# Attention gate of a two-layer decoder trunk: one silu over a head pair's z tiles in place of bound, exponential, logarithm, exponential and product

## The chip, the cores and the metric

The kernel runs on the 8 cores of one Trainium2 chip, one sequence of the batch on each core, with the same program. The metric is the device time of the slowest core in microseconds (us), the median of the runs.

## The reference, cut to what matters

Layer A is a gated short convolution. Layer B is stick-breaking attention over 16 heads of 64, which work here as 8 pairs; then its output is gated by silu(z), where q and z come from one projection:

```python
def stick_breaking_layer(x, c, k, v, mod_w, mod_b, norm_g, w_qz, w_out):
    ...
    proj = h @ w_qz
    q, z = jnp.split(proj, 2, axis=-1)
    o = stick_breaking_attention(split_heads(q), k, v)
    ...
    o = o * jax.nn.silu(z)
    return x + gate[:, None, :] * (o @ w_out)
```

x has 2048 positions of 1024 features for each of 8 sequences; the layers are followed by a final RMS norm.

## The kernel before, in words

Features lie on the 128 partitions and positions along the free dimension, in four tiles of 512 (`TT`). One core does one sequence in three parts.

**First part** (up to about 430 us). The modulation is reduced on VectorE while its weights stream in (L898), then 32 steps of layer A: four projections of 8 matmuls each (L655), evictions on ScalarE (L804 to L814; L806 is a silu) and VectorE, the output projection (L562). Norms use a logarithm and an exponential (L777, L779). At its end, `plan.front` runs the 16 projections of head pair 0 and the last tile's output projection and norm.

**Attention** (about 430 to 1100 us). 160 units: a unit is a head pair jh, a query tile qt of 512 and a block b of 256 keys. A chain is all blocks of one (jh, qt), from the last to the first, 2 qt + 2 of them, so a pair has 20 units. A chain's first unit has only 256 query columns. Pairs 0 to 5 run one after the other; pairs 6 and 7 are mixed: chains (6,0) (6,1) (7,0) (7,1) (6,2) (7,2) (6,3) (7,3). The engines' programs are one loop over s, a software pipeline written out by hand:

- ScalarE in step s: L862 exponential of the running sum of unit s (`Pb`), L867 logarithm for unit s+1 in `DLb`, the plan's first and early parts, L877 exponential of the scores of unit s+4 (`Xb`, 2048 elements a partition, 1024 in a chain's first unit), then the plan's second and main parts.
- TensorE in step s: the parts first and early, L684 (waits for L862 of s), L692 (the sum of unit s+1, waits for L867), second part, L706 (attention times v of unit s-1), main part (here start the projections), L723 and in units on the diagonal L729 (scores of unit s+5, wait for L877 of s+4).
- VectorE in step s: L1089 (bound, unit s+3), L1093 (sum, s+2), first and early parts, L1100 (s+3), L1105 (product of unit s with L862's result), second and main parts, L1111 (s+3), and at a chain's end L1117: attention output times gate, into the gate's place.

**The plan.** `Plan` puts small tasks into the steps' parts. The next pair's weights are prepared (`prep`: bias matmuls L605 and L610, and 16 scalings of weights on VectorE, L956) and its k, q, v and z are projected for each of four tiles. All projections share one PSUM bank, so that a projection starts when the one before it has been evicted: k on VectorE (L973), q on ScalarE (L830), v on VectorE (L980), z on VectorE (L963). A queue is worked off one banked task a step: `start` takes the head in the main part, and `advance` puts the next step of a task in flight into the next first or second part. `ensure` pulls tasks forward that a unit needs. For a steady pair, counted in its 20 units from 0: units 0 to 16 start a task of the next pair each (k, q, v, z, k, q, v, z, prep, k, q, v, z, k, q, v, z); unit 17 has only the load of weights (on GpSimd's queue), and 18 and 19 have none. In numbers of s, pair 0's units are 0 to 19, pair 1's 20 to 39 and so on; z of pair 1's last tile is projected in step 11, of pairs 2 to 6 in steps 36, 56, 76, 96, 116, and of pair 7's tiles 1 and 3 in steps 123 and 132.

**The gate of a tile** has six steps (`z` tasks): 0 projection (L617); 1 VectorE adds the bias and bounds from below at `ZMIN` (L963, to fp32 `zb`); 2, 3 and 4 ScalarE: exp(-z) (L834), ln(1 + .) (L837), exp(- .) (L840), all in fp32 `ez`; 5 VectorE: `zb * ez` to bf16 `zg` (L967). `zb` and `ez` are one tile each.

```python
e.tensor_scalar(out=zb, in0=bank(t), scalar1=bias3[:, buf, 3:4], scalar2=ZMIN, op0=ALU.add, op1=ALU.max)   # L963
e.activation(out=ez, in_=zb, func=AF.Exp, scale=-1.0)            # L834
e.activation(out=ez, in_=ez, func=AF.Ln, bias=1.0, scale=1.0)    # L837
e.activation(out=ez, in_=ez, func=AF.Exp, scale=-1.0)            # L840
e.tensor_tensor(out=gate(t.jh, t.tt), in0=zb, in1=ez, op=ALU.mult)  # L967
```

**The last part**: output projection of the four tiles (L568), squares, the final norm and the output's DMA, of which three tiles run inside the loop.

## Time and profile before

| | us |
|---|---|
| median of 3 runs | 1136.89 |
| lowest, highest run | 1136.68, 1140.08 |
| profiled execution: span of its slowest core (1) | 1136.3 |
| spans of the 8 cores in it | 1126.1 to 1136.3 |
| busy in the span: TensorE, VectorE, ScalarE | 968.2, 903.7, 780.4 |

The page gives no time of the profiled execution beside its span, and the span is 0.6 us under the median of the runs. In the rows below, a time is in us from the span's start unless it is said to be ns; PE is TensorE, DVE VectorE, ACT ScalarE, and L12 is line 12 of the kernel before. An instruction's start and duration overlap a little with the next one's of its engine. "[1.50 <-X L5]" says that the engine sat idle for 1.50 us and that X's instruction of line 5 ended it.

### The profile page before, as it was taken

The page shows a single profiled execution, that of the slowest core. Times are in us where ns is not written, and L with a number is a line of the kernel's source. Part 1 is how long each engine was busy: PE and PEld are TensorE (multiplying, and loading weights), DVE is VectorE, ACT ScalarE, POOL GpSimd, SP SyncE. Part 2 cuts the span into 40 slices and gives each one's busy share as a digit, 9 for nine tenths or more (in the row PEclk, how much of TensorE's full clock was granted, in tenths as well). Part 3 has the DMA queues.
Part 4 walks back from the last instruction along what each step waited for, and adds up shares of the span by engine and source line. Part 5 has one row for each costly group of instructions (what it writes and reads, how often), then busy time and mean ns, then how long its engine had stood idle before and what let it go on. Part 6 is the DMA issues. An engine that isn't in the chain of part 4 may idle for free.

```text
span 1136.3 us, 19272 instructions; the slowest of 8 cores (1126.1 to 1136.3 us)
## 1 busy us (share of the span) xinstructions
PE 968.2 (85%) x6112; PEld 408.5 (36%) x6112; DVE 903.7 (80%) x1531; ACT 780.4 (69%) x935; POOL 99.9 (9%) x111
## 2 busy tenths in 40 slices
PE   0379979899899877888998988989989999888886
PEld 0035434334344444323333433433334334332222
DVE  0553778788556555999999999999999999978886
ACT  0225414326545326899999999998999998976783
POOL 0023201111165000000000000000000000000000
PEclk9989989989999989999999999999999999999998
DMA  8979973565040012020001020020020020102013
GB/s 207 223 180 173 233 229 121 160 193 158 0 75 1 1 19 38 1 38 1 2 3 36 2 35 4 1 38 1 2 38 1 1 39 1 20 1 75 35 40 148
DMA packets 27490, 73.13 MB, mean 64 GB/s; under 512 B 2176, under 2 KB 2176, under 8 KB 27392
## 3 DMA queue, kind: packets, MB, share of 16 engines
q1 hardware_dynamic: 19904, 48.83, 13.6%
q0 software_dynamic: 7488, 23.07, 11.7%
q8 instruction: 52, 0.85, 0.3%
q14 instruction: 46, 0.38, 0.1%
HBM read 84.47 MB, written 8.39 MB: 82 GB/s over the span
## 4 chain that ended last, share of the span: by engine, by line
PE 48%; ACT 17%; DVE 13%; issue 13%; DMA 8%; DVEq 0%; ACTq 0%; SPq 0%
PE ps L655 11%; PE ps L617 8%; DMA xT_sb<-modT 5%; ACT scratch_sb L877 5%; PE ps L562 4%; PE ps L692 4%; PE ps L568 4%; PE ps L626 4%; ACT scratch_sb L867 4%; PE ps L723 3%; ACT scratch_sb L862 3%; DMA xn_sb<-modT 3%; PE ps L706 3%; PE ps L729 2%; PE ps L684 2%
## 5 line engine op out<-in xcount | busy, mean ns | idle before, releaser
L877 ACT ACTIVATE scratch_sb<-ps 128x2048 bf16<-128x2048 f32 (+1 forms) x160 | 274.1, 1713 | 52.1 <-PE ps L729 27.8
L617 PE MATMUL ps<-xn_sb,wch_sb 128*128 128x512 bf16 x768 | 185.1, 385 | 20.9 <-DVE scratch_sb L980 6.4
L1105 DVE TENSOR_TENSOR scratch_sb<-scratch_sb 128x2048 bf16<-128x2048 bf16 (+1 forms) x160 | 178.0, 1113 | 4.0 <-ACT scratch_sb L862 3.7
L655 PE MATMUL ps<-xn_sb,scratch_sb 128*128 128x512 bf16 x768 | 176.4, 380 | 0.0
L867 ACT ACTIVATE scratch_sb<-scratch_sb 128x1024 bf16<-128x1024 bf16 (+1 forms) x160 | 157.6, 985 | 0.0
L862 ACT ACTIVATE scratch_sb<-ps 128x1024 bf16<-128x1024 f32 (+1 forms) x160 | 151.2, 945 | 9.0 <-PE ps L692 9.0
L1089 DVE TENSOR_SCALAR scratch_sb<-scratch_sb 128x2048 bf16<-128x2048 bf16 (+1 forms) x160 | 101.7, 635 | 34.4 <-ACT scratch_sb L877 34.3
L617 PEld LDWEIGHTS ps<-xn_sb,wch_sb 128*128 128x128 bf16 x768 | 69.2, 98 | 123.7 <-issue 55.3
L692 PE MATMUL ps<-scratch_sb,cst_sb 128*128 128x512 bf16 (+1 forms) x320 | 89.5, 361 | 24.4 <-ACT scratch_sb L867 23.6
L655 PEld LDWEIGHTS ps<-xn_sb,scratch_sb 128*128 128x128 bf16 x768 | 74.8, 98 | 89.2 <-issue 1.8
L723 PE MATMUL ps<-scratch_sb 64*128 64x512 bf16 (+1 forms) x640 | 90.7, 361 | 15.1 <-ACT scratch_sb L877 15.1
L1111 DVE TENSOR_TENSOR scratch_sb<-scratch_sb 128x1024 bf16<-128x1024 bf16 (+1 forms) x160 | 101.0, 631 | 0.3
L1093 DVE TENSOR_TENSOR scratch_sb<-scratch_sb 128x1024 bf16<-128x1024 bf16 (+1 forms) x160 | 101.0, 632 | 0.1
L706 PE MATMUL ps<-scratch_sb 128*64 128x512 bf16 (+1 forms) x640 | 94.1, 374 | 0.0
L655 PE MATMUL ps<-xn_sb,wch_sb 128*128 128x512 bf16 x256 | 66.2, 414 | 16.4 <-DVE xn_sb L920 15.8
L684 PE MATMUL ps<-scratch_sb,cst_sb 128*128 128x512 bf16 (+1 forms) x256 | 70.4, 357 | 10.2 <-ACT scratch_sb L862 10.1
L806 ACT ACTIVATE scratch_sb<-ps,scratch_sb 128x512 f32<-128x512 f32 x32 | 22.0, 688 | 73.1 <-PE ps L655 73.0
L898 DVE SCALAR_TENSOR_TENSOR xn_sb<-xn_sb,scratch_sb 128x1024 f32<-128x1024 f32 x40 | 51.5, 1300 | 19.5 <-DMA xn_sb<-modT 19.5
L457 POOL TENSOR_TENSOR scratch_sb<-scratch_sb 128x512 f32<-128x512 f32 x32 | 45.7, 1428 | 238.6 <-ACT scratch_sb L814 238.6
L768 ACT ACTIVATE scratch_sb<-xT_sb 128x512 bf16<-128x512 f32 x64 | 35.4, 619 | 43.6 <-DMA xT_sb<-xT 23.2
L1100 DVE TENSOR_SCALAR scratch_sb<-scratch_sb 128x1024 bf16<-128x1024 bf16 (+1 forms) x160 | 62.8, 392 | 0.1
L626 PE MATMUL ps<-wch_sb,xn_sb 128*128 128x128 bf16 x1024 | 62.7, 219 | 0.0
(92 smaller groups left out, 1166.8 us busy)
## 6 DMA issues: line engine op xcount, KB each, us to landing
xn_sb<-modT SPq DMA_DIRECT2D x40, 512.0 KB, 4.3
xT_sb<-modT SPq DMA_DIRECT2D x24, 512.0 KB, 14.0
wch_sb<-wB POOLq DMA_DIRECT2D x16, 512.0 KB, 6.5
xT_sb<-xT SPq DMA_DIRECT2D x3, 2048.0 KB, 28.0
scratch_sb<-wA POOLq DMA_DIRECT2D x12, 512.0 KB, 13.7
outT<-xT_sb SPq DMA_DIRECT2D x3, 2048.0 KB, 7.2
wch_sb<-wA POOLq DMA_DIRECT2D x4, 512.0 KB, 11.8
xT_sb<-xT POOLq DMA_DIRECT2D x4, 512.0 KB, 5.7
```

The costliest lines, as they stand in the source:

```text
L617: m = e.matmul(bank(t), lhsT=wch[:, buf, kc, g * 128:(g + 1) * 128], rhs=xn[:, t.tt, kc, :], start=(kc == 0), stop=(kc == 7))
L626: m = e.matmul(bank(t)[:, ii * 128:(ii + 1) * 128], lhsT=xn[:, t.tt, kc, k0:k0 + 255:2], rhs=wch[:, buf, kc, 128:256], start=(kc == 0), st ...
L655: i = e.matmul(ps[:, (4 * k + gi) % 6, :], lhsT=WCH(j)[:, kc, g * 128:(g + 1) * 128], rhs=xn[:, tt, kc, :], start=(kc == 0), stop=(kc == 7))
L692: i = e.matmul(ps[:, 4 + hh, c0_of(u):TT], lhsT=U, rhs=DLb[:, u % NL, hh, c0_of(u):TT], start=first(u), stop=True, skip_group_check=True)
L706: i = e.matmul(ps[hs, 6, c0_of(u):TT], lhsT=Vt[:, jh % 2, 2 * b + par, hs], rhs=Xb[:, u % NX, par, hh, c0_of(u):TT], start=first(u) and pa ...
L723: i = e.matmul(ps[:, 2 * par + hh, c0_of(u):TT], lhsT=kT[hs, jh % 2, k0:k0 + 255:2], rhs=qT[hs, jh % 2, qt * TT + c0_of(u):(qt + 1) * TT], ...
L862: e.activation(out=Pb[:, u % 2, :, c0:TT], in_=ps[:, 4:6, c0:TT], func=AF.Exp, scale=-1.0).then_inc(s_P, 1)
L867: e.activation(out=DLb[:, u % NL, :, c0:TT], in_=DLb[:, u % NL, :, c0:TT], func=AF.Ln, bias=1.0, scale=1.0).then_inc(s_L, 1)
L877: e.activation(out=Xb[:, u % NX, :, :, c0:TT].rearrange("p a b c -> p (a b) c"), in_=ps[:, 0:4, c0:TT], func=AF.Exp, scale=0.125).then_inc ...
L1089: e.tensor_scalar(out=X, in0=X, scalar1=EMAX, scalar2=None, op0=ALU.min).then_inc(s_min, 1)
L1093: e.tensor_tensor(out=DLb[:, v % NL, :, c0_of(v):TT], in0=Xv[:, 1], in1=Xv[:, 0], op=ALU.add).then_inc(s_D, 1)
L1105: e.tensor_tensor(out=Xs, in0=Xs, in1=Pb[:, s % 2, None, :, c0s:TT].to_broadcast([128, 2, 2, TT - c0s]), op=ALU.mult).then_inc(s_A, 1)
```

## The change

The bound, the three ScalarE operations of a tile and the product go. VectorE adds the bias and keeps z of two tiles as fp32 (`z32pair`): in a new buffer `zz` of two tiles, which takes the room of `ez` and `zb`, or for tiles 0 and 1 of pairs 0 to 6 in the still unused gate rows of the next pair. A new task `silu` runs once all z tiles that it covers are there (`SILUS`): for pairs 0 to 6 one task over four tiles, two activations of 1024 elements a partition; for pair 7 two tasks over two tiles, one activation each. It has no bank, is queued behind z of its last tile, and runs on ScalarE. In the part ahead of the attention loop it starts in step 22 of 24. `z` tasks have two steps instead of six. The waits of L1117 count silu activations.

```diff
--- before.py
+++ after.py
@@ -44,10 +44,12 @@
     return [(no, c) for no, k0 in SQUARES.items() for c in {0: (0, 1, 2, 3), 1: (4, 5, 6, 7)}.get(k - k0, ())]
 
 
+SILUS = {jh: {3: 0} if jh < 7 else {1: 0, 3: 2} for jh in range(8)}
+SILU_COUNT = lambda jh, tt: 2 * jh + tt // 2 + 1
+
 EMAX = 2.0 ** 31
 WO_STEPS, OUTS_EARLY = 3, 9
 
-ZMIN = -60.0
 BIG = 2.0 ** 30
 
 
@@ -66,7 +68,6 @@
     **{("prep", i): ["fold"] * 2 for i in range(2, 10)},
     ("k", 0): ["pj"], ("q", 0): ["pj"], ("v", 0): ["pj"], ("z", 0): ["pj"],
     ("k", 1): ["kev"], ("q", 1): ["qev"], ("v", 1): ["vev"], ("z", 1): ["zb"],
-    ("z", 2): ["ez"], ("z", 3): ["zl"], ("z", 4): ["zs"], ("z", 5): ["zg"],
     ("out", 0): ["out"], ("out", 1): ["xb"],
     ("sq", 0): ["sq"] * 3, ("sq", 1): ["sq"] * 3, ("sq", 2): ["sq"] * 2,
     ("fin", 0): ["st"] * 8, ("fin", 1): ["ln", "rst"], ("fin", 2): ["fx"] * 3, ("fin", 3): ["fx"] * 3, ("fin", 4): ["fx"] * 2,
@@ -121,7 +122,7 @@
                 need.append(("v", jh, b // 2))
                 self.chain_of[s - 1] = chain
                 if b == 0:
-                    need.append(("z", jh, qt))
+                    need.append(("silu", jh, min(t for t in SILUS[jh] if t >= qt)))
             if s + 5 < n:
                 jh, qt, b = units[s + 5]
                 need += [("k", jh, b // 2), ("q", jh, qt)]
@@ -160,7 +161,10 @@
         for i, (kind, tt) in enumerate(order):
             if jh == 7:
                 ready = 116 if kind != "v" else 122
-            self.add(ready, Task(kind, jh, tt, nsteps=6 if kind == "z" else 2, after=[self.task[("prep", jh, 0)]] if i == 0 else ()))
+            self.add(ready, Task(kind, jh, tt, nsteps=2, after=[self.task[("prep", jh, 0)]] if i == 0 else ()))
+            if kind == "z" and tt in SILUS[jh]:
+                zs = [self.task[("z", jh, t)] for t in range(SILUS[jh][tt], tt + 1)]
+                self.add(ready, Task("silu", jh, tt, jo=SILUS[jh][tt], bank=False, after=zs))
             if i == 7 and 0 < jh < 7:
                 self.add(ready, Task("prep", jh + 1, nsteps=10))
         if jh + 2 < 8:
@@ -179,8 +183,9 @@
         after.bankno, after.bank_free = 6, ("b3", 2)
         for i in range(2):
             self.step(after, i, self.front_after)
-        tasks = [t for _, t in self.queue if t.kind in "kqvz"]
-        self.queue = [e for e in self.queue if e[1] not in tasks]
+        tasks = [t for _, t in self.queue if t.kind in ("k", "q", "v", "z")]
+        silu = self.task[("silu", 0, 3)]
+        self.queue = [e for e in self.queue if e[1] not in tasks and e[1] is not silu]
         sums = [Task("sum", 0, 3, jo, nsteps=4, bank=False) for jo in range(8)]
         norm = Task("norm", 0, 3, nsteps=3, bank=False)
         freed = {}
@@ -189,6 +194,7 @@
         for i in range(8):
             begin[i].append(sums[i])
         begin[11].append(norm)
+        begin[22] = [silu]
         for i in range(24):
             self.advance(self.front)
             for t in begin.get(i, ()):
@@ -197,7 +203,8 @@
                     t.bankno = (128 + p) % 6
                     t.bank_free = ("gemm", 128 + p - 6) if p < 6 else (FREED_BY[tasks[p - 6].kind], tasks[p - 6].at[FREED_BY[tasks[p - 6].kind]])
                 self.step(t, 0, self.front)
-                self.inflight.append([t, 1])
+                if not t.done:
+                    self.inflight.append([t, 1])
             if 4 <= i < 20 and i % 2 == 0:
                 self.step(after, i // 2, self.front)
         assert not self.inflight and after.done
@@ -321,8 +328,7 @@
 
         vbias = cb_([2, 128], F32)
         bias3 = cb_([2, 4], F32)
-        ez = cb_([1, TT], F32)[:, 0, :]
-        zb = cb_([1, TT], F32)[:, 0, :]
+        zz = cb_([2, TT], F32)
         Xb = cb_([NX, 2, 2, TT], BF16)
         DLb = cb_([NL, 2, TT], BF16)
 
@@ -385,7 +391,7 @@
         s_silc, s_sq, s_ln, s_rst = sem("s_silc"), sem("s_sq"), sem("s_ln"), sem("s_rst")
         s_csb, s_sz, s_bs, s_acc, s_halo, s_carry = (sem("s_" + k) for k in ("csb", "sz", "bs", "acc", "halo", "carry"))
         s_E, s_L, s_P = sem("s_E"), sem("s_L"), sem("s_P")
-        s_qev, s_ez, s_zb, s_zl, s_zs = sem("s_qev"), sem("s_ez"), sem("s_zb"), sem("s_zl"), sem("s_zs")
+        s_qev, s_zb = sem("s_qev"), sem("s_zb")
 
         s_red, s_mod, s_der, s_nA, s_nB = sem("s_red"), sem("s_mod"), sem("s_der"), sem("s_nA"), sem("s_nB")
         s_zero, s_b4 = sem("s_zero"), sem("s_b4")
@@ -408,6 +414,15 @@
         last = lambda u: units[u][2] == 0
         masked = lambda u: units[u][2] >= 2 * units[u][1]
         gate = lambda jh, qt: zg[:, jh, tl(qt)]
+
+        def z32pair(jh, t0):
+
+            if jh == 7 or t0 == 2:
+                return zz
+            return zg[:, jh + 1, :].bitcast(F32).rearrange("p (a b) -> p a b", a=2)
+
+        z32 = lambda jh, tt: z32pair(jh, tt // 2 * 2)[:, tt % 2, :]
+        z32_free = lambda jh, tt: 2 * jh + tt // 2 if jh == 7 else 2 * jh if tt >= 2 else 0
         BG = ps[:, 7, :]
         bank = lambda t: ps[:, t.bankno, :]
 
@@ -829,15 +844,11 @@
                             w.wait_ge(s_qk, 20 * (t.jh - 1))
                         e.activation(out=qT[:, buf, tl(t.tt)], in_=bank(t), func=AF.Identity, bias=bias3[:, buf, 2:3],
                                      scale=1.0).then_inc(s_qev, 1)
-                    elif t.kind == "z" and i == 2:
-                        w.wait_ge(s_zb, t.at["zb"])
-                        e.activation(out=ez, in_=zb, func=AF.Exp, scale=-1.0).then_inc(s_ez, 1)
-                    elif t.kind == "z" and i == 3:
-                        w.wait_ge(s_ez, t.at["ez"])
-                        e.activation(out=ez, in_=ez, func=AF.Ln, bias=1.0, scale=1.0).then_inc(s_zl, 1)
-                    elif t.kind == "z" and i == 4:
-                        w.wait_ge(s_zl, t.at["zl"])
-                        e.activation(out=ez, in_=ez, func=AF.Exp, scale=-1.0).then_inc(s_zs, 1)
+                    elif t.kind == "silu":
+                        w.wait_ge(s_zb, 4 * t.jh + t.tt + 1)
+                        for t0 in range(t.jo, t.tt + 1, 2):
+                            e.activation(out=zg[:, t.jh, t0 * TT:(t0 + 2) * TT].rearrange("p (a b) -> p a b", a=2), in_=z32pair(t.jh, t0),
+                                         func=AF.Silu).then_inc(s_zg, 1)
                     elif t.kind == "sum" and i == 2:
                         squares(7, [t.jo], sq)
                     elif t.kind == "norm" and i == 0:
@@ -958,13 +969,9 @@
                     elif t.kind == "z" and i == 1:
                         w.wait_ge(s_pj, t.at["pj"])
                         w.wait_ge(s_b3, 2 * t.jh + 1)
-                        if t.at["zb"] > 1:
-                            w.wait_ge(s_zg, t.at["zb"] - 1)
-                        e.tensor_scalar(out=zb, in0=bank(t), scalar1=bias3[:, buf, 3:4], scalar2=ZMIN, op0=ALU.add, op1=ALU.max).then_inc(s_zb, 1)
-                    elif t.kind == "z" and i == 5:
-                        w.wait_ge(s_zb, t.at["zb"])
-                        w.wait_ge(s_zs, t.at["zs"])
-                        e.tensor_tensor(out=gate(t.jh, t.tt), in0=zb, in1=ez, op=ALU.mult).then_inc(s_zg, 1)
+                        if z32_free(t.jh, t.tt) > 0:
+                            w.wait_ge(s_zg, z32_free(t.jh, t.tt))
+                        e.tensor_scalar(out=z32(t.jh, t.tt), in0=bank(t), scalar1=bias3[:, buf, 3:4], scalar2=None, op0=ALU.add).then_inc(s_zb, 1)
                     elif t.kind == "k" and i == 1:
                         w.wait_ge(s_pj, t.at["pj"])
                         w.wait_ge(s_b3, 2 * t.jh + 1)
@@ -1113,7 +1120,7 @@
                 if 0 <= u < n and last(u):
                     jh, qt, b = units[u]
                     w.wait_ge(s_av, u + 1)
-                    w.wait_ge(s_zg, 4 * jh + qt + 1)
+                    w.wait_ge(s_zg, SILU_COUNT(jh, qt))
                     e.tensor_tensor(out=gate(jh, qt), in0=ps[:, 6, :], in1=gate(jh, qt), op=ALU.mult).then_inc(s_oz, 1)
 
             for jo in range(8):
```

## Rows read from the trace of the kernel before

**Rows 1.** The page: its first line.

```profile
span 1136.3 us, 19272 instructions; the slowest of 8 cores (1126.1 to 1136.3 us)
```

**Rows 2.** Stretches: PE, PEld, DVE, ACT, POOL busy (instructions), PEclk, DMA share, GB/s.

```profile
647.00:727.00 80.00, 72.57 (x532) 29.79 (x528) 76.67 (x139) 75.25 (x77) 1.11 (x2) 1.00 0.08 14
```

**Rows 3.** Waits of TensorE, 672 to 752, last row 692 to 752: us, times, longest.

```profile
PE ps L692 <- ACT scratch_sb L867: 3.1, 7, 0.9
PE ps L723 <- ACT scratch_sb L877: 1.8, 3, 0.8
PE ps L617 <- DVE scratch_sb L963: 1.1, 1, 1.1
PE ps L617 <- DVE scratch_sb L980: 0.9, 1, 0.9
PE ps L684 <- ACT scratch_sb L862: 0.5, 1, 0.5
...
PE ps L692 <- ACT scratch_sb L867: 1.4, 4, 0.5
```

**Rows 4.** Timeline of ScalarE in unit 17 of a pair: start, us, instruction.

```profile
755.71 1.88 ACT L877 ACTIVATE scratch_sb<-ps 128x2048 bf16<-128x2048 f32 x1 [1.47 <-PE ps L729]
757.49 0.62 ACT L834 ACTIVATE scratch_sb<-scratch_sb 128x512 f32<-128x512 f32 x1
758.01 1.02 ACT L862 ACTIVATE scratch_sb<-ps 128x1024 bf16<-128x1024 f32 x1
```

**Rows 5.** Groups of VectorE instructions, 567 to 807: the product of the gate.

```profile
L967 DVE TENSOR_TENSOR scratch_sb<-scratch_sb 128x512 bf16<-128x512 f32 x12 | 8.2, 684 | 0.0
```

**Rows 6.** Timeline of ScalarE at one of the 14 table loads.

```profile
195.65 0.69 ACT L814 ACTIVATE scratch_sb<-ps,scratch_sb 128x512 f32<-128x512 f32 x1 [2.33 <-PE ps L655]
196.36 1.28 ACT L777 ACT_TABLE_LOAD   x1
197.65 0.60 ACT L777 ACTIVATE scratch_sb<-ps 128x512 f32<-128x512 f32 x1
```

**Rows 7.** Groups of ScalarE instructions: the silu of the conditioning vector.

```profile
L782 ACT ACTIVATE scratch_sb<-scratch_sb 128x1024 f32<-128x1024 f32 x1 | 1.1, 1056 | 0.0
```

**Rows 8.** Timeline of TensorE behind unit 17 of another pair.

```profile
679.13 0.59 PE L684 MATMUL ps<-scratch_sb,cst_sb 128*128 128x512 bf16 x2 [0.49 <-ACT scratch_sb L862]
```

**Rows 9.** Waits of TensorE, 443 to 497 (pair 0 up to unit 12).

```profile
PE ps L692 <- ACT scratch_sb L867: 3.7, 6, 1.4
```

**Rows 10.** ScalarE's idle times in the mixed pairs; waits of TensorE, 917 to 982.

```profile
925.64 1.88 ACT L877 ACTIVATE scratch_sb<-ps 128x2048 bf16<-128x2048 f32 x1 [0.40 <-PE ps L729]
949.63 1.88 ACT L877 ACTIVATE scratch_sb<-ps 128x2048 bf16<-128x2048 f32 x1 [0.90 <-PE ps L729]
...
PE ps L692 <- ACT scratch_sb L867: 2.5, 5, 0.8
```

**Rows 11.** Timeline of ScalarE ahead of the attention loop.

```profile
429.76 0.63 ACT L834 ACTIVATE scratch_sb<-scratch_sb 128x512 f32<-128x512 f32 x1 [3.75 <-DVE scratch_sb L963]
...
433.06 1.02 ACT L877 ACTIVATE scratch_sb<-ps 128x1024 bf16<-128x1024 f32 x1 [0.93 <-PE ps L729]
```

**Rows 12.** A gap of TensorE, and stretches with the granted clock, columns as in rows 2.

```profile
1100.58 1.01 PE L684 MATMUL ps<-scratch_sb,cst_sb 128*128 128x512 bf16 x2 [3.12 <-ACT scratch_sb L862]
...
1100.00:1103.00 3.00, 2.42 (x8) 0.46 (x8) 2.90 (x5) 3.00 (x6) 0.00 (x0) 0.59 0.00 0
768.00:771.00 3.00, 3.00 (x14) 0.89 (x12) 1.89 (x3) 1.75 (x3) 0.00 (x0) 0.76 0.00 0
```

**Rows 13.** The chain that ended last: the same unit in three pairs, start, us.

```profile
649.77 1.89 ACT scratch_sb L877
...
729.81 1.89 ACT scratch_sb L877
...
811.08 1.89 ACT scratch_sb L877
```

## The prediction

> **What bounds the kernel now.** The page comes first: the slowest core spans 1136.3 us [rows 1], so the profiled execution stands 0.6 us under the median of the runs, 1136.89. The work that the change touches is in the attention stage. The view of stretches shows one steady head pair, 80 us for 20 units: TensorE busy 72.6, VectorE 76.7, ScalarE 75.3 [rows 2]. No engine is full; the three are chained tightly, and each loses a few us to the others. So I don't ask which engine is busiest but where TensorE, which every unit passes twice, stands still. The waits of TensorE over one pair (672 to 752) add up to 3.1 + 1.8 + 1.1 + 0.9 + 0.5 = 7.4 us [rows 3], which with 72.6 busy gives the 80. Of these, the last row of the group says that from 692 to 752 ScalarE accounts for only 1.4 us; VectorE's two waits, 1.1 and 0.9, lie there too. The other 4.0 us lie in 672 to 692.
>
> That place can be read in the plan. A pair's 16 projections and one preparation go one to a unit, and run out after unit 16 of 20. In units 17 to 19 TensorE has attention work alone, VectorE no eviction and no folding, and ScalarE keeps all it had: it runs from 755.71 with no gap to the next pair (its beginning: [rows 4]) and decides when each unit ends. Before that, units 0 to 16 are TensorE's, with small waits.
>
> **What the change removes.** For each of 32 z tiles three operations of ScalarE. One lasts 0.62 us, but as neighbours overlap the next starts 0.52 later (757.49 to 758.01) [rows 4]: 1.56 us for a tile, 6.2 for a pair. VectorE loses the product, 684 ns each, twelve in three pairs [rows 5]; it moves the next by about 0.60, 2.4 us for a pair. VectorE's add from PSUM stays, without the bound and with the same shape; I cost that at nothing, in either direction below 0.1 us a tile. TensorE's work, the projections' order and the banks stay, as a bank is freed by the same eviction as before.
>
> **What it adds.** Silu is not in the table that serves exponential and logarithm: in the first stage each change of function shows a table load of 1.28 us. It starts at 196.36 when the activation of 195.65 has ended at 196.34, and the next starts at 197.65 when it is over [rows 6]: nothing overlaps it, and it comes behind the wait. A silu of 1024 fp32 elements lasts 1056 ns [rows 7], about 0.96 up to the next. The plan has nine groups: pairs 0 to 6 one each of two silus, pair 7 two of one silu. A group costs 1.28 + 0.96 + 1.06 + 1.28 = 4.6 us, or 3.6 with one silu. In sum ScalarE even gains: 32 x 1.56 = 50 us less, 7 x 4.6 + 2 x 3.6 = 39 more. But what was spread over twelve places of a pair comes as one block, and the block's place decides. The Trainium skill (ScalarE: Activation LUTs, What ACT_TABLE_LOAD costs) puts a change of table at 2.66 us, a drain of 1.38 after the load; rows 6 leave no room for that drain, so by this trace a switch is 1.28. By the page's figure the nine groups would be about 25 us dearer than in my sum.
>
> **Where the block falls.** z of the last tile is projected in unit 16 and evicted in the first part of unit 17; the silus go to the main part of unit 17, on ScalarE behind that unit's score exponential (L877) and ahead of the next unit's L862. So it stands at the start of the three units where ScalarE decides alone. Now L862 follows L877's start by 758.01 - 755.71 = 2.30 us [rows 4]. Then it follows by 1.88 (the load waits out the whole exponential) + 4.6 = 6.49: 4.19 later. What is queued behind it on ScalarE is the chain L862, L867, and TensorE's L684 and L692 wait for these, VectorE's L1105 too. Two removed operations, 0.52 each, still follow in units 18 and 19. The stretch gets 4.19 - 1.04 = **3.15 us longer**, and nothing there hides it: TensorE has already caught up, as its wait of 0.49 for L862 at 679.13 shows [rows 8]. That wait becomes 0.49 + 4.19 = 4.7 us.
>
> **What units 0 to 16 give back.** At most TensorE's waits there: 1.4 marked as ScalarE's, all of them near z operations; by the starts of the matmuls some waits are 0.1 to 0.2 us longer than marked, and I put ScalarE's share at 1.4 to 2.2. Of VectorE's two, the 0.9 shrinks by the 0.6 of one product ahead of it; the 1.1 stays, since VectorE works without a pause between the two evictions and no product lies between them. So 2.0 to 3.0 us, I take 2.6 (the starts are the better measure). Net **+0.55 for each of pairs 1 to 4**, +2.2.
>
> **The other pairs.** Pair 0 has more to win: ScalarE's waits marked L867 alone are 3.7 us before its block [rows 9]; with 0.6 from VectorE I take 4.4 less, 3.15 more: -1.3. From unit 117 on, pairs 6 and 7 are mixed and projections fill every unit. The block of pair 6 costs 4.19 less the 0.4 that ScalarE idles at 925.64; its pair's own gain is 2.6: +1.2. Pair 7's blocks of 3.6 cost 4.19 - 0.96 = 3.23 each, the first less the idle 0.9 at 949.63, the second less 1.04 as its units hold no projection: 2.3 + 2.2. TensorE's waits for L867 from 917 to 982 are 2.5 [rows 10], and go: +2.0. Ahead of the attention loop, the group of pair 0 takes 4.6 us from 429.76 where now 433.06 begins the first exponential [rows 11]: 1.3 at most, 0 at least, as ScalarE idles 0.93 there and TensorE still projects for pair 1; I take 0, and pay 1.3 if that cover is gone. Sum: +2.2 - 1.3 + 1.2 + 2.0 = **+4.1 us**.
>
> **The clock.** After TensorE stood still for 3.12 us at 1097 the granted clock was 0.59 in the next 3 us, that is, mostly the lower level of 1.2 GHz instead of 2.4 [rows 12]. After the load of weights and inputs there are six gaps over 2.55 us in the trace, and half clock follows each; one of 2.52 was not followed. The blocks make eight gaps of 3.5 to 4.7. At present one of the pairs 1 to 4 has such a fall at its end (0.76 from 768 to 771), and pair 0 has one. Its cost can be read: L877 of the same unit starts at 649.77, 729.81 and 811.08; a period is 80.04 without and 81.27 with the fall [rows 13], 1.2 us. Eight falls of 1.2 less the two of now: **+7.2 us**. Sum 4.1 + 7.2 = 11.3; on the median, 1136.9 + 11.3 = **1148 us**.
>
> **The rivals.** The forecast, block paid in full and clock falling after most blocks, has a chance of 0.50 and its own range 1142 to 1155.
> - *The clock stays up* (0.13): For it: four of the five steady pairs of a core end without a fall, though ScalarE decides there now too. Against: rows 12. Then 1136.9 + 4.1 = 1141.
> - *Faster, as the queues absorb the block* (0.16): the place is unit 17. If VectorE and TensorE still hold work from unit 16 when the block begins, ScalarE's 4.2 us overlap it. The blocks' delays add up to 5 x 3.15 + 3.8 + 2.3 + 2.2 = 24 us; if half is hidden, the gaps are short, the clock stays, and the time is 1141 - 12 = 1129. It decides from about a quarter hidden. For it: VectorE is busy 76.7 of 80, ahead of both. Against: L862's wait at 679.13 stands right behind unit 17.
> - *The gains of units 0 to 16 don't come* (0.12), as VectorE becomes the bound with its folds: without the 5 x 2.6, 4.4 and 2.5 that I counted, at most 20 more, 1168; with half, 1158.
> - *The change doesn't load tables* (0.05): if one set served all three functions, 18 x 1.28 = 23 us less: 1125. The first stage, where silu and logarithm change sets each time, speaks against it.
> - *A switch costs more than its load* (0.04): if ScalarE pauses another 1.4 us for each of 18 loads, 25 us more: 1173. Rows 6 speak against it. The skill's page above states such a drain.
>
> **Numbers.** A measurement of this kernel tells about 0.3% from no change, 3.4 us. Under 1133.5 lie most of the absorbed block and the missing loads: 0.18. Within, a third of the case with the clock up and the edges: 0.12. Slower: 0.70. The range of 8 in 10 reaches from 1130, in the middle of the absorbed case, to 1160, over half of the lost gains.
>
> **What would show it.** ScalarE's busy time in a steady pair falls from 75.3 to about 73.5, VectorE's to about 74. Eighteen more table loads of 1.28 us. TensorE has one wait for L862 of over 4 us in a pair, after which the granted clock falls to half; its waits elsewhere in the pair fall to about 1. A period grows from 80.04 to 81.8. The forecast is wrong if the wait behind the silus is under 3 us (absorbed), if the clock stays at 1.00 in units 18 to 0 (then near 1141), or if a period is under 80.

## The result, and the profile after

The change made the kernel slower: the ratio to the kernel before is 1.0147 (95% interval 1.012 to 1.0174), that is 16.7 us on a median of 1136.8 for the kernel before over six runs. The profiled run of the change took 1153.2 us. Executions in which one die shows a lower clock and a longer time, as both kernels have them now and then (three of the change's six, at 1233 to 1268 us, and cores 0 to 3 of the profiled run of e4 below), are in no comparison here.

The page of the kernel after, first line and busy times:

```profile
span 1151.7 us, 19016 instructions; the slowest of 8 cores (1144.5 to 1151.7 us)
...
PE 975.1 (85%) x6112; PEld 410.7 (36%) x6112; DVE 884.6 (77%) x1499; ACT 772.3 (67%) x873; POOL 100.8 (9%) x111
```

Its lines are shifted: L862 is now L873, L867 is L878, L877 is L888, L684 is L699, L692 is L707, L617 is L632, L706 is L721, L723 is L738, L729 is L744, VectorE's L963 is L974 and L980 is L987. The groups of ScalarE by form show what was added (with one more load at L888):

```profile
L850 ACT ACTIVATE scratch_sb<-scratch_sb 128x1024 bf16<-128x1024 f32 x16 | 16.1, 1049 | 0.1
L850 ACT ACT_TABLE_LOAD x9 | 11.5, 1283 | 3.8 <-DVE scratch_sb L974 3.7
L873 ACT ACT_TABLE_LOAD x8 | 10.3, 1283 | 0.1
```

So the loads came, eighteen more. The place of the block, timeline of ScalarE in unit 17 of a steady pair (the place of [rows 4]):

```profile
756.09 1.88 ACT L888 ACTIVATE scratch_sb<-ps 128x2048 bf16<-128x2048 f32 x1 [1.45 <-PE ps L744]
757.99 1.28 ACT L850 ACT_TABLE_LOAD   x1
759.28 2.00 ACT L850 ACTIVATE scratch_sb<-scratch_sb 128x1024 bf16<-128x1024 f32 x2
761.30 1.28 ACT L873 ACT_TABLE_LOAD   x1
762.59 1.02 ACT L873 ACTIVATE scratch_sb<-ps 128x1024 bf16<-128x1024 f32 x1
```

The next chain operation follows the exponential by 762.59 - 756.09 = 6.50 us. What TensorE sees of it (timeline of TensorE, the place of [rows 8]), then two later rows of the same pair:

```profile
763.76 1.01 PE L699 MATMUL ps<-scratch_sb,cst_sb 128*128 128x512 bf16 x2 [4.71 <-ACT scratch_sb L873]
764.71 1.01 PE L707 MATMUL ps<-scratch_sb,cst_sb 128*128 128x512 bf16 x2
...
819.12 1.89 PE L632 MATMUL ps<-xn_sb,wch_sb 128*128 128x512 bf16 x8 [0.64 <-DVE scratch_sb L987]
...
823.90 1.89 PE L632 MATMUL ps<-xn_sb,wch_sb 128*128 128x512 bf16 x8 [1.05 <-DVE scratch_sb L974]
```

The pairs of matmuls behind the gap take 1.01 us where they took 0.59 [rows 8]: half clock. The stretches of the same core agree (columns as in [rows 2]; the third from the right is the granted clock):

```profile
759.00:842.00 83.00, 73.78 (x529) 30.16 (x528) 74.37 (x136) 74.31 (x69) 1.06 (x2) 0.96 0.08 14
762.00:765.00 3.00, 1.24 (x3) 0.27 (x4) 1.28 (x2) 2.99 (x4) 0.00 (x0) 0.50 0.17 34
765.00:768.00 3.00, 3.00 (x13) 0.63 (x12) 2.78 (x5) 2.02 (x3) 0.00 (x0) 0.52 0.00 0
768.00:771.00 3.00, 1.60 (x14) 0.53 (x11) 1.10 (x3) 2.52 (x3) 0.00 (x0) 1.00 0.00 0
```

And the waits of TensorE, 759 to 842, which answer to [rows 3]:

```profile
PE ps L699 <- ACT scratch_sb L873: 4.7, 1, 4.7
PE ps L738 <- ACT scratch_sb L888: 2.2, 2, 1.4
PE ps L632 <- DVE scratch_sb L974: 1.0, 1, 1.0
PE ps L632 <- DVE scratch_sb L987: 0.6, 1, 0.6
PE ps L707 <- ACT scratch_sb L878: 0.5, 1, 0.5
```

Of the seven small waits for L867 one is left, and one wait of 4.7 us has come. In units 1 to 16 (779 to 836) TensorE waits for VectorE alone, 1.0 + 0.6 us; the rest stands in the units around the block.

**A finer measure.** The part ahead of the attention stage ends at another time on each core and in each run (423 to 433 us before), which blurs differences of a few us. So I compare the time from the first to the last start of the score exponential, 160 of them, which one line of the trace gives. The kernel before and after, both on core 4 (count, shortest, median and longest ns, first and last start):

```profile
L877 ACT ACTIVATE scratch_sb<-ps x160: 1003/1877/1938, 427.5 to 1090.1; 128x2048 bf16<-128x2048 f32 x128, 128x1024 bf16<-128x1024 f32 x32
```

```profile
L888 ACT ACTIVATE scratch_sb<-ps x160: 1003/1877/1907, 425.9 to 1104.0; 128x2048 bf16<-128x2048 f32 x128, 128x1024 bf16<-128x1024 f32 x32
```

That is 662.6 against 678.1. Over all cores it is 662.3 to 663.0 before (one core 664.5) and 678.1 to 682.1 after: core by core 15 to 20 us more, 16.8 on the mean.

The first start is at 427.7 on the mean of eight cores in both. But it differs by 10 us from core to core, and that hides a loss ahead of it, which the timeline of ScalarE shows (kernel after, core 4):

```profile
422.61 2.00 ACT L850 ACTIVATE scratch_sb<-scratch_sb 128x1024 bf16<-128x1024 f32 x2
424.63 1.28 ACT L888 ACT_TABLE_LOAD   x1
425.92 1.02 ACT L888 ACTIVATE scratch_sb<-ps 128x1024 bf16<-128x1024 f32 x1
```

TensorE had begun the last matmuls that this first exponential reads (L744) at 423.92. On every core the exponential starts 2.00 us behind that point, where it was 0.71 (behind L729) before: the silus and the load of pair 0 keep it waiting for 1.3 us. In the kernels below without table loads or without gate work (e1, e5, e8) it is 0.71 again.

The starts of single exponentials, read from the timelines of all eight cores, split it (exponential 17 is the one that the first block follows, 42 the second, then each 20th):

| exponentials | before, us | after, us | difference | forecast |
|---|---|---|---|---|
| 1 to 17 | 64.9 | 59.9 | -5.0 | -4.4 |
| 17 to 42 | 97.7 | 98.9 | +1.2 | +0.55 |
| 42 to 122, four periods | 320.8 to 321.4 | 331.6 to 333.4 | +10.6 to +12.6, mean +11.3 | +5.8 |
| 122 to 160 | 179.0, one 180.6 | 187.0 or 189.9 | +8.0 or +10.9, mean +9.3 | +9.4 |

The forecast column splits the sum of the prediction: five gains of 2.6, pair 0's 4.4, the blocks 5 x 3.15, 3.8, 2.3 and 2.2, the 2.5 of the mixed pairs, and six more falls of the clock at 1.2, three of them in the four periods and three behind. Most of the miss is in the four periods. The first row counts from an exponential that starts 1.3 us late; from TensorE's last matmuls ahead of it the difference is -3.7.

The two lengths of the last row are the clock's. In the cores with 189.9 (0, 2, 5 and 6) the fall behind pair 6's block costs 1.3 us more, and a further fall comes at exponential 130, behind a wait of 2.26 us, which is as long in the cores with 187.0 and isn't followed by one there. The next projection, timelines of TensorE on core 0 and core 1:

```profile
956.46 3.25 PE L632 MATMUL ps<-xn_sb,wch_sb 128*128 128x512 bf16 x8
```

```profile
961.67 1.90 PE L632 MATMUL ps<-xn_sb,wch_sb 128*128 128x512 bf16 x8
```

### The profile page after: what moved, and what is told of

It reads as the page before. It is cut to its first block, busy times and chain, and to the rows that moved or that the text cites. A ratio compares the mean times of both kernels' runs of the same rounds, so it can differ in the third digit from the quotient of the medians.

```text
span 1151.7 us, 19016 instructions; the slowest of 8 cores (1144.5 to 1151.7 us)
## 1 busy us (share of the span) xinstructions
PE 975.1 (85%) x6112; PEld 410.7 (36%) x6112; DVE 884.6 (77%) x1499; ACT 772.3 (67%) x873; POOL 100.8 (9%) x111
## 4 chain that ended last, share of the span: by engine, by line
PE 50%; DVE 14%; ACT 12%; issue 12%; DMA 9%; SPq 2%; DVEq 0%; ACTq 0%; POOL 0%; POOLq 0%
PE ps L632 11%; PE ps L670 9%; DMA xT_sb<-modT 7%; PE ps L577 4%; PE ps L721 4%; PE ps L738 4%; PE ps L707 4%; PE ps L583 4%; PE ps L641 4%; ACT scratch_sb L888 3%; PE ps L699 3%; PE ps L744 2%; ACT scratch_sb L873 2%; DVE wch_sb L967 2%; DMA xn_sb<-modT 2%
## 5 line engine op out<-in xcount | busy, mean ns | idle before, releaser
L888 ACT ACTIVATE scratch_sb<-ps 128x2048 bf16<-128x2048 f32 (+1 forms) x160 | 273.4, 1709 | 74.6 <-PE ps L744 38.8
L632 PE MATMUL ps<-xn_sb,wch_sb 128*128 128x512 bf16 x768 | 188.1, 389 | 18.5 <-DVE xn_sb L941 6.2
L1112 DVE TENSOR_TENSOR scratch_sb<-scratch_sb 128x2048 bf16<-128x2048 bf16 (+1 forms) x160 | 177.9, 1112 | 32.3 <-ACT scratch_sb L873 32.3
L873 ACT ACTIVATE scratch_sb<-ps 128x1024 bf16<-128x1024 f32 (+1 forms) x160 | 150.5, 940 | 11.6 <-PE ps L707 11.5
L878 ACT ACTIVATE scratch_sb<-scratch_sb 128x1024 bf16<-128x1024 bf16 (+1 forms) x160 | 156.6, 979 | 0.0
L632 PEld LDWEIGHTS ps<-xn_sb,wch_sb 128*128 128x128 bf16 x768 | 70.0, 99 | 124.0 <-issue 57.5
L738 PE MATMUL ps<-scratch_sb 64*128 64x512 bf16 (+1 forms) x640 | 92.4, 367 | 16.1 <-ACT scratch_sb L888 16.1
L699 PE MATMUL ps<-scratch_sb,cst_sb 128*128 128x512 bf16 (+1 forms) x256 | 73.6, 371 | 36.5 <-ACT scratch_sb L873 36.5
L707 PE MATMUL ps<-scratch_sb,cst_sb 128*128 128x512 bf16 (+1 forms) x320 | 92.6, 372 | 9.3 <-ACT scratch_sb L878 8.0
L721 PE MATMUL ps<-scratch_sb 128*64 128x512 bf16 (+1 forms) x640 | 97.0, 384 | 0.0
```

The costliest lines, as they stand in the source:

```text
L632: m = e.matmul(bank(t), lhsT=wch[:, buf, kc, g * 128:(g + 1) * 128], rhs=xn[:, t.tt, kc, :], start=(kc == 0), stop=(kc == 7))
L699: e.matmul(ps[:, 4 + hh, c0_of(u):TT], lhsT=SL, rhs=DLb[:, u % NL, hh, c0_of(u):TT], start=False, stop=True, skip_group_check=True)
L707: i = e.matmul(ps[:, 4 + hh, c0_of(u):TT], lhsT=U, rhs=DLb[:, u % NL, hh, c0_of(u):TT], start=first(u), stop=True, skip_group_check=True)
L721: i = e.matmul(ps[hs, 6, c0_of(u):TT], lhsT=Vt[:, jh % 2, 2 * b + par, hs], rhs=Xb[:, u % NX, par, hh, c0_of(u):TT], start=first(u) and pa ...
L738: i = e.matmul(ps[:, 2 * par + hh, c0_of(u):TT], lhsT=kT[hs, jh % 2, k0:k0 + 255:2], rhs=qT[hs, jh % 2, qt * TT + c0_of(u):(qt + 1) * TT], ...
L873: e.activation(out=Pb[:, u % 2, :, c0:TT], in_=ps[:, 4:6, c0:TT], func=AF.Exp, scale=-1.0).then_inc(s_P, 1)
```

## The experiments

All were run on eight cores. "Period" is the time of 20 exponentials in pairs 1 to 4, "stage" the measure just introduced; where cores differ, the trace shows a fall of the clock on some and not on others, or a longer one. e1 to e4 ran on another chip than e5 to e8: the kernel before took about 1139.7 us beside them and about 1135.5 beside e5 to e8. So across the table ratios can be compared, and times of whole kernels can't.

| kernel | ratio to before | period | stage |
|---|---|---|---|
| before | 1 | 80.04 (one of four 80.8 to 81.3) | 662.3 to 663.0 |
| the change | 1.0147 [1.012, 1.0174] | 83.1 to 83.3 (18 of 32), 82.5 to 82.9 (12), 84.7 (2) | 678.1 to 682.1 |
| e1, no table switch | 0.9944 [0.9921, 0.9968] | 78.7, or 79.7 to 80.4 | 651.3 to 651.9, or 655.6 to 655.8 |
| e2, TensorE kept busy | 1.0122 [1.0103, 1.014] | 81.56 | 671.9 to 675.0 |
| e3, before with switches | 1.0195 [1.0158, 1.0231] | 83.1 to 85.8 | 682.7 to 683.1, one 679.8 |
| e4, before with z first | 0.9962 [0.9947, 0.9977] | 79.93 | 659.1 to 659.3 |
| e5, no gate work on ScalarE | 0.9781 [0.9763, 0.98] | 76.81 | 637.7 to 638.4 |
| e6, change, z first in each four | 1.0136 [1.0114, 1.0157] | 81.9 to 82.2, one 82.4 | 675.1 to 677.3 |
| e7, change, all z first | 1.0117 [1.0101, 1.0133] | 82.0 to 82.2, two 82.6 | 674.8 to 677.0 |
| e8, block without table loads | 1.0105 [1.0088, 1.0121] | 82.4 to 83.0, or 83.0 to 84.6 | 673.0 to 676.1 |

**e1, no table switch.** The gate is exp(z) instead of silu(z).

```diff
-                                         func=AF.Silu).then_inc(s_zg, 1)
+                                         func=AF.Exp).then_inc(s_zg, 1)
```

> The changed kernel with exp in place of silu in the 16 gate activations (the gate's values are then exp(z), all else stays): no table switch is left in the attention stage. My theory (the block of a group is paid in full, and the clock fall behind it too): a block shrinks from 4.6 to 2.0 us, TensorE's gap behind it from 4.7 to about 2.1, and the granted clock no longer falls there. A steady pair takes 83.0 - 2.6 - 1.7 = about 78.8 us, and the whole about 1152 - 8 x 2.6 - 8 x 1.5 = 1120 us (1115 to 1128), below the kernel before. Rival A (the block is hidden by work still queued, the loss comes from elsewhere): 1145 to 1153. Rival B (the block is paid, the clock costs nothing as ScalarE decides there): 1131.

The block is then 2.0 us, and TensorE's wait behind it 1.87. On core 3 the clock stayed up and the period is 78.7; on core 1 it fell (timelines of TensorE, first core 3, then core 1):

```profile
747.60 0.59 PE L699 MATMUL ps<-scratch_sb,cst_sb 128*128 128x512 bf16 x2 [1.87 <-ACT scratch_sb L873]
748.55 0.59 PE L707 MATMUL ps<-scratch_sb,cst_sb 128*128 128x512 bf16 x2 [0.35 <-ACT scratch_sb L878]
```

```profile
752.15 0.59 PE L699 MATMUL ps<-scratch_sb,cst_sb 128*128 128x512 bf16 x2 [1.87 <-ACT scratch_sb L873]
753.10 1.01 PE L707 MATMUL ps<-scratch_sb,cst_sb 128*128 128x512 bf16 x2 [0.35 <-ACT scratch_sb L878]
```

I had expected more than was measured. A period without a fall is 78.7, as expected (78.8), but no core was free of falls in all four periods, and on three of them each period was 80.0 to 80.4. The kernel took 1132.7 us and not 1115 to 1128: 7 us under the kernel before on that chip where I had reckoned with 17 (1136.9 less 1120). Without the loads the change would be a small gain.

**e2, TensorE kept busy.** The change, with 18 matmuls of no use to anyone in the gap, so that the clock has no reason to fall.

```diff
                     i.then_inc(s_qk, 1)
+                    if s in (12, 37, 57, 77, 97):
+                        w.wait_ge(s_zb, 8 if s == 12 else 4 * (s // 20 + 2))
+                        for _ in range(18):
+                            e.matmul(ps[:, 7, :], lhsT=SL, rhs=xn[:, 0, 0, :], start=True, stop=True)
```

> The changed kernel with 18 more matmuls of 512 columns into the free projection bank in the gap behind the silus of pairs 1 to 5 (units 12, 37, 57, 77, 97), about 3.9 us of work in a gap of 4.7; nothing reads them. My theory: the gap's end is set by ScalarE and doesn't move, the clock stays at 1.00 behind those five blocks, a steady pair falls from 83.0 to 81.3 us, the whole by 5 x 1.7 = 8 us to 1144 (1140 to 1148). Rival (the clock costs nothing there, as ScalarE decides): 1152, unchanged, though the clock stays up.

```profile
751.00 4.05 PE L750 MATMUL ps<-xn_sb,cst_sb 128*128 128x512 bf16 x18
755.88 0.59 PE L699 MATMUL ps<-scratch_sb,cst_sb 128*128 128x512 bf16 x2 [0.83 <-ACT scratch_sb L877]
```

All 32 periods that I read, four on each of eight cores, are 81.54 to 81.57, against 83.1 to 83.3 in most of the change's: the fall of the clock costs 1.65 us there, 0.9 to 1.4 in twelve periods and 3.1 in two (in these a second fall follows), 1.54 on the mean. (L877 is the exponential of the sum in this kernel, and L892 that of the scores.)

Behind the first block, in pair 0, it costs nothing. From exponential 17 to 21 all cores take 19.20 us in the change and in e2 alike, though the clock differs (stretches behind the block, the change and then e2, both on core 0):

```profile
491.00:500.00 9.00, 7.52 (x26) 1.32 (x26) 6.98 (x11) 9.00 (x9) 0.00 (x0) 0.59 0.02 5
```

```profile
503.00:512.00 9.00, 5.17 (x28) 1.25 (x27) 6.32 (x9) 8.99 (x9) 0.00 (x0) 1.00 0.10 21
```

ScalarE is busy without a pause in both (9.00 and 8.99 of 9), and TensorE is not, even at the lower clock. So the rival of e2, that the clock costs nothing, is right for that block and wrong for the four behind it.

The stage is shorter by 5.6 us on the mean of the cores. For the kernel as a whole I had expected 8 us less; the ratio went from 1.0147 to 1.0122, with intervals that overlap, so a gain of the whole isn't shown. In the profiled execution the stage began at 431.9 on the mean of the cores, against 427.7; why isn't known.

**e3, the switches alone.** The kernel before, with one silu of two elements, and so two table loads, in unit 17 (it rewrites columns of the modulation that are no longer read).

```diff
                 part(plan.main[s])
+                if s in (12, 37, 57, 77, 97):
+                    w.wait_ge(s_mod, 4)
+                    w.wait_ge(s_der, 14)
+                    e.activation(out=mod[:, 0:2], in_=vecs[:, 0:2], func=AF.Silu)
```

> The kernel before, with nothing removed, and one silu of 2 elements a partition in the main part of units 12, 37, 57, 77 and 97, where the changed kernel has its groups of pairs 1 to 5: two table loads and 0.2 us, 2.8 us of ScalarE. My theory: each is paid in full, TensorE's wait for L862 there grows from 0.5 to 3.3 us, after which the clock falls: 5 x (2.8 + 1.2 to 1.7) less the falls of before = +18 to +20, 1155 (1150 to 1160). Rival absorbed: under 1145. Rival without clock price: 1151.

```profile
766.38 1.28 ACT L884 ACT_TABLE_LOAD   x1
767.68 0.20 ACT L884 ACTIVATE mod_sb<-vecs_sb 128x2 f32<-128x2 f32 x1
767.89 1.28 ACT L862 ACT_TABLE_LOAD   x1
```

TensorE's wait for L862 behind it grows from 0.49 to 3.42 us, so nothing hides these 2.8 us on ScalarE. A period grows by 3.1 to 5.8, the clock's falls included, and the four periods take 336.7 us on the mean: more than in the whole change (332.4), which also gives something back. The ratios of the kernels, 1.0195 and 1.0147, have intervals that overlap.

**e4, the kernel before with z first.** For pairs 1 to 6 the order of projections in each four is z, k, q, v, so that no gate operation is left for units 17 to 19.

```diff
-        order = [(kind, tt) for tt in range(NTT) for kind in "kqvz"]
+        order = [(kind, tt) for tt in range(NTT) for kind in ("zkqv" if 0 < jh < 7 else "kqvz")]
```

> The kernel before with the projections of pairs 1 to 6 in the order z, k, q, v instead of k, q, v, z: the last tile's exponential, logarithm and exponential leave units 17 to 19, where by my theory ScalarE decides alone, for units 14 to 16, where TensorE does. Theory: 1.0 to 1.56 us less for each of pairs 0 to 5, 6 to 9 in all: 1129 (1126 to 1132). Rival (ScalarE doesn't decide there more than elsewhere, only sums count): 1137, unchanged within 0.2%.

The stage became 3.4 us shorter, not the 6 to 9 expected. The stretch behind unit 17, from exponential 42 to 46, did shrink by 1.27 us (14.66 to 13.39), but the moved operations then cost 1.17 us from exponential 46 to 62 (65.38 to 66.55), as waits of TensorE: its waits for L867 in units 1 to 16 grow from 1.4 to 2.5 us (waits over one whole period):

```profile
PE ps L692 <- ACT scratch_sb L867: 3.6, 9, 0.6
PE ps L723 <- ACT scratch_sb L877: 1.7, 2, 0.9
PE ps L617 <- DVE scratch_sb L980: 1.2, 1, 1.2
PE ps L684 <- ACT scratch_sb L862: 0.2, 1, 0.2
```

The period fell by only 0.1. Of the 3.4 us, 1.4 lies in pair 0, up to exponential 17, and 1.4 in the four periods, where 0.4 is the shorter period and the rest one fall of the clock less. Still this is the one version here that beats both kernels and keeps the output: 0.9962, with an interval that leaves out 1.

**e5, no gate work on ScalarE.** The change without its silus; z is written by VectorE's eviction straight into the gate (the gate is z itself).

```diff
-                        w.wait_ge(s_zb, 4 * t.jh + t.tt + 1)
-                        for t0 in range(t.jo, t.tt + 1, 2):
-                            e.activation(out=zg[:, t.jh, t0 * TT:(t0 + 2) * TT].rearrange("p (a b) -> p a b", a=2), in_=z32pair(t.jh, t0),
-                                         func=AF.Silu).then_inc(s_zg, 1)
+                        pass
...
-                        e.tensor_scalar(out=z32(t.jh, t.tt), in0=bank(t), scalar1=bias3[:, buf, 3:4], scalar2=None, op0=ALU.add).then_inc(s_zb, 1)
+                        e.tensor_scalar(out=gate(t.jh, t.tt), in0=bank(t), scalar1=bias3[:, buf, 3:4], scalar2=None, op0=ALU.add).then_inc(s_zb, 1)
```

> The change with its silus taken out and nothing in their place: VectorE's eviction writes z straight into the gate as bf16, so the gate is z itself (the silu is left out), and nothing stands behind unit 17. It tells what the removal of the old operations gives alone. My theory: a pair is 80.04 now; the block costs 4.7, the fall of the clock 1.7, and 83.2 is what they make of it, so without both a pair takes 76.6 (76 to 77.5), no clock falls, the time from the first to the last score exponential falls from 662.7 to about 641 (638 to 645), and the kernel takes about 1116 (1112 to 1120). Rival, by my prediction's own sizes (2.6 given back in units 1 to 16, 1.04 in units 18 and 19): 76.4, which is the same within the noise. Rival that VectorE is the bound of units 1 to 16 (the removal gives nothing there): a pair 79, stage 655, kernel 1129.

Stretches, and TensorE's waits over one period of core 1 (in this kernel L885 is the exponential of the scores, L875 the logarithm, L969 and L982 the evictions of z and v on VectorE):

```profile
729.76:806.57 76.81, 72.12 (x530) 29.94 (x529) 74.04 (x135) 69.53 (x64) 1.05 (x3) 1.00 0.08 15
```

```profile
PE ps L738 <- ACT scratch_sb L885: 1.7, 2, 0.9
PE ps L707 <- ACT scratch_sb L875: 1.2, 3, 0.5
PE ps L632 <- DVE scratch_sb L969: 1.1, 1, 1.1
PE ps L632 <- DVE scratch_sb L982: 0.6, 1, 0.6
```

Every period on every core is 76.8. The removal alone is worth 80.04 - 76.81 = 3.2 us a pair and 2.2% of the kernel. With e2 the rest is read off: the block costs 81.56 - 76.81 = 4.75, which is the whole of 6.50 less the 1.77 by which the chain operation follows the exponential when nothing lies between (669.62 to 671.39 on core 0). The kernel came out at 0.9781 x 1135.6 = 1110.7 us, a little under the 1112 to 1120 that I expected.

The starts split a period at the fourth exponential behind the block (first number exponentials 42 to 46, second 46 to 62):

| | 42 to 46 | 46 to 62 |
|---|---|---|
| before, no fall | 14.66 | 65.38 |
| e5, no gate work | 13.39 | 63.43 |
| e2, block, no fall | 18.13 | 63.43 |
| the change | 19.7 to 19.9, some 19.1 to 19.5, twice 21.3 | 63.41 to 63.44 |
| e6, block behind unit 14 | 13.39 | 68.6 to 69.1 |

The block and the fall behind it lie in the first column wholly, and what the removal gives in units 0 to 16 lies in the second: 1.95 us, the same in three kernels. (The change differs from e5 in one more thing: z waits as fp32 in a buffer that must be free. As the second column is the same in both, that costs nothing.)

**e6 and e7, the block elsewhere.** The change with other orders of projections in pairs 1 to 6; the block then stands behind unit 14 (e6) or unit 4 (e7).

```diff
-        order = [(kind, tt) for tt in range(NTT) for kind in "kqvz"]
+        order = [(kind, tt) for tt in range(NTT) for kind in ("zkqv" if 0 < jh < 7 else "kqvz")]
```

```diff
-        order = [(kind, tt) for tt in range(NTT) for kind in "kqvz"]
+        order = [("z", tt) for tt in range(NTT)] + [(kind, tt) for tt in range(NTT) for kind in "kqv"] if 0 < jh < 7 else [(kind, tt) for tt in range(NTT) for kind in "kqvz"]
```

> The change with z ahead of k, q and v for each of the four tiles in pairs 1 to 6, so that the block of two table loads and two silus stands behind unit 14 and not behind unit 17; same operations. Theory that the block is paid in full wherever it stands, since the engines are chained everywhere: a period 82.5 to 83.2, stage +15 to +19 as in the change, ratio 1.012 to 1.017. Rival, that the place decides: projections of TensorE and evictions of VectorE are still to come in units 15 and 16, and absorb part of it: TensorE's wait for the exponential of the sum is under 3 us, no fall of the clock, a period 79 to 81, ratio 0.995 to 1.003. I give the first 0.4, the second 0.6 as TensorE in those units is the engine that the others wait for.

> The change with all four z projections of a pair ahead of its k, q and v in pairs 1 to 6, so that the block stands behind unit 4 and twelve projections are still to come. Theory that the place decides: TensorE has a projection to do in each unit, but issues it in order with the attention work, so it can run ahead by a projection or two only (0.9 us each), and the rest of 4.6 is made up while ScalarE, with 2.4 us a tile less to do, works off its lag: a period 78 to 80.5, no fall of the clock, stage 645 to 660, ratio 0.988 to 1.0. Rival that the block is paid in full wherever it stands: 82.5 to 83.2, ratio 1.012 to 1.017.

Here my expectation fell. I gave the absorbing of the block the better chance, with a period of 79 to 81 for e6 and 78 to 80.5 for e7, and it is 81.9 to 82.6. It lies nearer the other theory, paid in full, but mostly 0.3 to 0.5 under its range too, which began at 82.5. TensorE's longest wait of one pair in e6, then its timeline at the block in e7 (e7's L707 reads what L878, the logarithm, wrote):

```profile
PE ps L699 <- ACT scratch_sb L873: 3.9, 1, 3.9
```

```profile
701.54 1.90 PE L632 MATMUL ps<-xn_sb,wch_sb 128*128 128x512 bf16 x8
703.37 0.61 PE L738 MATMUL ps<-scratch_sb 64*128 64x512 bf16 x4
708.51 0.59 PE L707 MATMUL ps<-scratch_sb,cst_sb 128*128 128x256 bf16 x2 [4.53 <-ACT scratch_sb L878]
709.02 1.06 PE L721 MATMUL ps<-scratch_sb 128*64 128x512 bf16 x4
710.02 2.76 PE L632 MATMUL ps<-xn_sb,wch_sb 128*128 128x512 bf16 x8
```

TensorE had the next projection to do, and VectorE had freed its bank (L980, 703.62 to 704.37), but it stands behind L707 and L721 in a fixed order and was begun only at 710.02. The one at 701.54 was done before the wait and covers none of it. Nor does the period show that a lag is made up later. Where it is spent, TensorE's busy time shows: one period of e6, then one of e7.

```profile
753.73:835.72 81.99, 73.36 (x530) 30.05 (x529) 74.12 (x135) 74.55 (x69) 1.06 (x3) 0.98 0.08 14
```

```profile
757.65:839.68 82.03, 73.18 (x530) 30.36 (x529) 74.37 (x135) 74.48 (x68) 1.05 (x3) 0.98 0.08 14
```

Against e5, TensorE is busy for 1.2 us more in e6 and 1.1 in e7, which is the lower clock, and waits 4.0 and 4.3 more; in the change it was 1.7 and 4.4. So most of the block is paid here too. Whether the missing 0.4 us of e6 is hidden, no run shows: a version of e6 with TensorE kept busy is missing. The stage is about 675.5 in both against 679.7 in the change, on the mean of the cores.

**e8, the same block without table loads.** Exponentials alone, four of 1024 and one of 512, in pairs 1 to 6 (the gate is exp(z); pairs 0 and 7 have plain exponentials and no load).

```diff
+                        if 0 < t.jh < 7:
+                            e.activation(**two(0)).then_inc(s_blk, 1)
+                            e.activation(**two(2)).then_inc(s_blk, 1)
+                            w.wait_ge(s_blk, 3 * t.jh - 2)
+                            e.activation(**two(0)).then_inc(s_blk, 1)
+                            w.wait_ge(s_blk, 3 * t.jh)
+                            e.activation(out=gate(t.jh, 0), in_=z32(t.jh, 0), func=AF.Exp).then_inc(s_zg, 1)
+                            e.activation(**two(2)).then_inc(s_zg, 1)
```

> The change with the same block in pairs 1 to 6 made of exponentials alone, as no table is loaded: four of 1024 elements and one of 512 in place of two loads and two silus, 4 x 0.96 + 0.52 and two short waits on the engine itself = about 4.5 to 4.6 us (the gate is exp(z), not silu; pairs 0 and 7 have one or two exponentials alone). Theory that a table load costs its 1.28 us and nothing else: period as in the change, 82.5 to 83.2, the wait of TensorE behind unit 17 4.6 to 4.8, clock falls after it; the stage +13 to +16 (pairs 0 and 7 have no loads, and gain 2 to 3 each). Rival that a load has a further cost beside its own duration (a drain, or a disturbance of other engines): a period under 82.

The block lasts from 750.55 to 755.07, 4.52 us, and the wait behind it is as long as that (timeline of TensorE):

```profile
756.22 1.01 PE L699 MATMUL ps<-scratch_sb,cst_sb 128*128 128x512 bf16 x2 [4.47 <-ACT scratch_sb L882]
```

(L882 is the exponential of the sum here.) The next chain operation follows the score exponential by 6.29 us, against 6.50. The periods, 82.4 to 83.0 on five cores and 83.0 to 84.6 on three, lie around those of the change, 83.15 on the mean against 83.10. So it is the time on ScalarE that counts, and a table load has no cost beside its 1.28 us and the 0.1 us by which it doesn't overlap the operation ahead (last section).

## Why the prediction was right, and where it was off

- **The block**: right in place, size and effect. L862 was to follow by 6.49 (1.88 + 4.6 is 6.48) and follows by 6.50; TensorE's wait was to be 4.7 and is 4.7. That nothing hides it was shown by e2 and e5 (4.75 for 4.6 of work), in pair 0 as well (19.20 against 14.45 from exponential 17 to 21). e6 and e7 show that in the units full of projections at least 4.0 of it are paid. The rival that the queues absorb it had named unit 17; it fails there, and mostly at units 14 and 4.
- **The price of a table load**: 1.28 us and no more, as rows 6 had said. e8 shows it with the loads replaced by nearly equal time (4.52 for 4.60). The drain of 1.38 us that the Trainium skill (ScalarE: Activation LUTs, What ACT_TABLE_LOAD costs) puts behind a load isn't there: the silu starts at 759.28 behind a load of 757.99 + 1.28 = 759.27.
- **What units 0 to 16 give back**: the step that missed in size. I took 2.6 a pair; it is 65.38 - 63.43 = 1.95. The marked waits for ScalarE, 1.4 us, went, and hardly more, where I had read 2.0 from the starts; of VectorE's wait of 0.9 [rows 3] 0.6 stayed in the change and in e5, where I had taken off the whole 0.6 of the product.
- **Units 17 to 19**: +3.15 forecast, 18.13 - 14.66 = +3.47 measured. The block is paid in full, and the three old operations gave 1.27 there and not 1.56.
- **The clock**: right that it falls after every block in pairs 1 to 4, but priced too low there. I read 1.2 us off the fall in [rows 13]; behind the block it is 83.2 - 81.56 = 1.65, most often. These three terms (0.65, 0.32 and 0.45 us a period) turn the 5.8 of the four periods into about 11. In pair 0 the fall costs nothing, which changed no sum, as I had one fall there before and after. Of the eight falls, the one behind pair 7's first block comes on four cores only; its wait is 2.26 us, where I had put all eight at 3.5 to 4.7.
- **Pairs 0, 6 and 7, and the front**: the table shows the pairs within 1.5 us, with opposite signs. The front, taken as 0, is not 0: the first exponential starts the full 1.3 us late, and by exponential 17 0.8 of it is made up (59.9 us against 60.65 in e5), so about 0.5 stays. Counted from TensorE's matmuls, which takes this in, the first row is -3.7 against -4.4.
- **Waits elsewhere**: I said that TensorE's other waits in a pair fall to about 1. They are 4.3, 2.7 of them in the units around the block, and 1.6 in units 1 to 16. By the prediction's own reading 4.0 of the 7.4 lay in units 17 to 19, and little of that could go.
- **Sum**: 11.3 us forecast, 16.7 measured; 1148 against about 1153, inside the range. The mechanism was right; the size was short by a third. The period was to be 81.8, and is 83.2: 80.04 - 3.23 + 4.75 + 1.65.
- Busy times per pair: VectorE was to fall to about 74 (it is 74.4), ScalarE to 73.5 (it is 74.3; the twelve overlapping operations had held 75.25 - 69.53 = 5.7 us of it and not 6.2).

**Where the expected gain went**: ScalarE and VectorE did lose work, worth 2.2% by itself (e5, which has no gate work on ScalarE at all). It was all paid back by one stretch of 4.6 us in each pair in which a tightly chained pipeline stands still, half of it table loads, and by the lower clock of TensorE behind it.

Left open: why the clock falls on one core and not on another behind the same wait; whether e6 hides a part of the block; and whether a block cut into smaller ones, at the price of more loads, would keep the clock up.

## What to carry to other kernels

Where several engines hand a short chain to each other and each is over 90% busy, ask of a batched operation not what it saves in busy time but how long its block keeps the chain waiting: the small operations spread between other work rode partly in the gaps here (5.7 us of them cost 3.2), and the block rode almost nowhere at the three places tried (4.0 to 4.4 of its 4.6 us came back as waits of TensorE). The function from another table added two loads to each block (18 for nine), so count blocks before functions. And price the clock's fall as a term of its own, from what TensorE has to do right behind the gap: it cost nothing in pair 0, and 0.9 to 3.1 us in the later ones.

## What the hardware showed unexpectedly

- The granted clock fell after a wait of 1.87 us on some cores and not on others in the same run (e1), with the same instructions around it. The prediction had read falls after gaps over 2.55 and none after one of 2.52, but the trace of the kernel before already has one behind a wait of 1.72 (TensorE's start at 1057.6 on core 1), and the change two behind a wait of 1.38 (its 84.7 us periods). So the length of the last wait alone doesn't tell.
- The eight cores' periods agree within 0.03 us where no clock falls (81.54 to 81.57 in e2, 76.79 to 76.82 in e5). So where cores differ by more in the other runs, the clock is the first thing to look at; the falls found account for the two lengths of the last part.
- A table load waits until the operation ahead is over (756.09 + 1.88 = 757.97, load at 757.99), where a computing operation starts about 0.1 us before that: in e8 the first exponential of the block starts 1.77 us behind the score exponential, of 1.88. Each block is 0.2 us longer for that.
